# High and low halves in the head products of a stick-breaking attention, and another order of the turned rows between two layers

## The diff under test

From 256 columns on, a head's scores and its products with the values are three fp32r products of halves in place of one fp32 product; those of 128 columns, and the small ones of the streams, stay fp32. ScalarE makes the high halves of keys and queries, and a separate fp32 copy of the first 128 keys. VectorE makes their low halves, both halves of the values, and those of the turned weights except the high half of one bank, which ScalarE makes. New tiles hold the halves; two of them lie where the fp32 copies were. Between the layers, the orders of the three engines are changed: key units 0 and 1 for row tile 0 now lie ahead of the turn of tile 2, and those of tile 1 ahead of the turn of tile 3; VectorE makes the low halves of the first turned rows ahead of a normalisation and a residual row, and some output rows and splits change places.

```diff
--- before.py
+++ after.py
@@ -46,6 +46,7 @@
 PARAMS_AT = (4, 6, 8, 10, 12)
 SINES, POWERS = 13, (15, 17)
 WL_AT = 114816
+FA_AT = 137536
 EARLY = 16768
 
 
@@ -1112,6 +1113,18 @@
         KR, VR, KTB, QR, QZB, ZM, TP, RL, WQ, WT, MASK, OS, WZ, OST = place(
             [(13, P), (13, P), (13, P), (2, TOK), (2, P), (3, 512), (3, 512), (3, 512), (3, 512), (3, 512), (3, 512), (TOK,), (2, P), (P,)])
         assert EARLY == 39 * P + 2 * TOK + 2 * P + 18 * 512 + TOK + 3 * P
+        AT = FA_AT + 4 * (EARLY + 2 * MEMW)
+        VH = nc.alloc_sbuf_tensor_at("VH", [P, 3, P], F32R, offset=AT)
+        VL = nc.alloc_sbuf_tensor_at("VL", [P, 3, P], F32R, offset=AT + 12 * P)
+        WTL = nc.alloc_sbuf_tensor_at("WTL", [P, 9 * P], F32R, offset=AT + 24 * P)
+        WTH = nc.alloc_sbuf_tensor_at("WTH", [P, 3, 512], F32R, offset=FA_AT + 4 * (39 * P + 2 * TOK + 2 * P + 12 * 512))
+        LOW_AT = (0, 4 * P, 7 * P)
+        AT = AT + 60 * P
+        KH = nc.alloc_sbuf_tensor_at("KH", [P, 4 * P], F32R, offset=FA_AT + 4 * 26 * P)
+        KL = nc.alloc_sbuf_tensor_at("KL", [P, 4 * P], F32R, offset=AT)
+        QH = nc.alloc_sbuf_tensor_at("QH", [P, 4 * P], F32R, offset=AT + 16 * P)
+        QL = nc.alloc_sbuf_tensor_at("QL", [P, 4 * P], F32R, offset=AT + 32 * P)
+        KF, = place([(P,)], at=EARLY + 2 * MEMW + 27 * P)
         s_q, s_qz, s_kr, s_vr = sem("q_rows"), sem("q_padded"), sem("k_rows"), sem("v_rows")
         s_kt, s_kte, s_z, s_zm = sem("k_turned"), sem("k_copied"), sem("z_ready"), sem("z_masked")
         s_ab, s_t, s_rl, s_e = sem("magnitudes"), sem("softplus_tail"), sem("positive_part"), sem("exponent_ready")
@@ -1156,15 +1169,22 @@
                     ins.then_inc(s_kt, 1)
 
             def scores():
-                pe.wait_ge(s_kte, h * 4 + 4)
+                pe.wait_ge(s_kte, h * 5 + 5)
                 pe.wait_ge(s_q, i * 16 + 16)
                 pe.wait_ge(s_qz, h + 1)
-                keys = KTB[:].rearrange("p j m -> p (j m)")
                 kw = dict(stop=True, skip_group_check=True)
-                pe.matmul(PS[:, 4, :], QR[:, r, 3 * P:4 * P], keys[:, 0:4 * P], start=True, **kw).then_inc(s_z, 1)
-                pe.matmul(PS[:, 5, 0:3 * P], QR[:, r, 2 * P:3 * P], keys[:, 0:3 * P], start=True, **kw)
-                pe.matmul(PS[:, 5, 3 * P:], QR[:, r, 0:P], keys[:, 0:P], start=False, **kw).then_inc(s_z, 1)
-                pe.matmul(PS[:, 6, 0:2 * P], QR[:, r, P:2 * P], keys[:, 0:2 * P], start=True, **kw)
+
+                def split_scores(bank, t):
+                    n = t * P + P
+                    qh, ql = QH[:, t * P:t * P + P], QL[:, t * P:t * P + P]
+                    pe.matmul(PS[:, bank, 0:n], qh, KH[:, 0:n], start=True, **kw)
+                    pe.matmul(PS[:, bank, 0:n], qh, KL[:, 0:n], start=False, **kw)
+                    return pe.matmul(PS[:, bank, 0:n], ql, KH[:, 0:n], start=False, **kw)
+
+                split_scores(4, 3).then_inc(s_z, 1)
+                split_scores(5, 2)
+                pe.matmul(PS[:, 5, 3 * P:], QR[:, r, 0:P], KF[:], start=False, **kw).then_inc(s_z, 1)
+                split_scores(6, 1)
                 pe.matmul(PS[:, 6, 3 * P:], QR[:, r, SEQ:TOK], KTB[:, 4, :], start=False, **kw)
                 for a in range(2):
                     for m in range(4):
@@ -1185,9 +1205,13 @@
                 pe.wait_ge(s_oe, h * 3 + 3)
                 pe.wait_ge(s_vr, h * 48 + 48)
                 kw = dict(skip_group_check=True)
-                pe.matmul(PS[:, 7, :], VR[:, 0, :], WT[:, 0, :], start=True, stop=False, **kw)
-                pe.matmul(PS[:, 7, P:], VR[:, 1, :], WT[:, 1, 0:3 * P], start=False, stop=False, **kw)
-                pe.matmul(PS[:, 7, 2 * P:], VR[:, 2, :], WT[:, 2, 0:2 * P], start=False, stop=False, **kw)
+                for kb in range(3):
+                    n = 512 - kb * P
+                    vh, vl = VH[:, kb, :], VL[:, kb, :]
+                    wh, wl = WTH[:, kb, 0:n], WTL[:, LOW_AT[kb]:LOW_AT[kb] + n]
+                    pe.matmul(PS[:, 7, kb * P:], vh, wh, start=(kb == 0), stop=False, **kw)
+                    pe.matmul(PS[:, 7, kb * P:], vh, wl, start=False, stop=False, **kw)
+                    pe.matmul(PS[:, 7, kb * P:], vl, wh, start=False, stop=False, **kw)
                 pe.matmul(PS[:, 7, 3 * P:], VR[:, 3, :], WT[:, 2, 2 * P:3 * P], start=False, stop=True, **kw).then_inc(s_o, 1)
                 pe.matmul(PS[:, 4, 0:P], WT[:, 1, 3 * P:], VR[:, 4, :], start=True, stop=False, **kw)
                 for a in range(2):
@@ -1269,11 +1293,13 @@
 
             def turn():
                 act.wait_ge(s_kt, h * 4 + 5)
-                act.activation(KTB[:, 0:4, :], PS[:, 4, :].rearrange("p (j m) -> p j m", m=P), ACT.Copy).then_inc(s_kte, 1)
+                act.activation(KF[:], PS[:, 4, 0:P], ACT.Copy)
+                act.activation(KH[:], PS[:, 4, :], ACT.Copy).then_inc(s_kte, 1)
                 act.wait_ge(s_kt, h * 4 + 8)
                 act.activation(KTB[:, 12, :], PS[:, 7, 0:P], ACT.Copy).then_inc(s_kte, 1)
                 act.wait_ge(s_q, i * 16 + 16)
                 act.wait_ge(s_zero, 9)
+                act.activation(QH[:, P:], QR[:, r, P:4 * P], ACT.Copy)
                 for a in range(2):
                     src = QR[:, r, SEQ:TOK].rearrange("p (m a i) -> p a m i", a=2, i=DSEQ)[:, a]
                     ins = act.activation(QZB[:, a, :].rearrange("p (m a i) -> p a m i", a=2, i=DSEQ)[:, a], src, ACT.Copy)
@@ -1302,7 +1328,8 @@
             def copy_weights():
                 act.wait_ge(s_wt, h + 1)
                 act.wait_ge(s_zero, 5)
-                act.activation(WT[:, 2, 0:3 * P], PS[:, 6, 0:3 * P], ACT.Copy)
+                act.activation(WTH[:, 2, 0:2 * P], PS[:, 6, 0:2 * P], ACT.Copy)
+                act.activation(WT[:, 2, 2 * P:3 * P], PS[:, 6, 2 * P:3 * P], ACT.Copy)
                 past = PS[:, 6, 3 * P:].rearrange("p (m a i) -> p a m i", a=2, i=DSEQ)
                 for a in range(2):
                     ins = act.activation(WZ[:, a, :].rearrange("p (m a i) -> p a m i", a=2, i=DSEQ)[:, a], past[:, a], ACT.Copy)
@@ -1326,6 +1353,10 @@
                 for x in range(1, 3):
                     dve.wait_ge(s_kt, h * 4 + 5 + x)
                     dve.tensor_copy(KTB[:, 4 * x:4 * x + 4, :], PS[:, 4 + x, :].rearrange("p (j m) -> p j m", m=P)).then_inc(s_kte, 1)
+                dve.wait_ge(s_kte, h * 5 + 4)
+                dve.tensor_tensor(KL[:], PS[:, 4, :], KH[:].bitcast(F32), ALU.subtract)
+                dve.wait_ge(s_qz, h + 1)
+                dve.tensor_tensor(QL[:, P:], QR[:, r, P:4 * P], QH[:, P:].bitcast(F32), ALU.subtract).then_inc(s_kte, 1)
 
             def later_sums():
                 for x in range(3):
@@ -1343,9 +1374,19 @@
                     dve.tensor_tensor(ZM[:, x, :], ZM[:, x, :], TP[:, x, :], ALU.subtract).then_inc(s_e, 1)
 
             def copy_weights():
+                dve.wait_ge(s_vr, h * 48 + 48)
+                mine(dve.tensor_copy(VH[:], VR[:, 0:3, :]))
+                mine.wait()
+                dve.tensor_tensor(VL[:], VR[:, 0:3, :], VH[:].bitcast(F32), ALU.subtract)
                 dve.wait_ge(s_wt, h + 1)
-                dve.tensor_copy(WT[:, 0, :], PS[:, 4, :])
-                dve.tensor_copy(WT[:, 1, :], PS[:, 5, :]).then_inc(s_wte, 1)
+                mine(dve.tensor_copy(WTH[:, 0, :], PS[:, 4, :]))
+                mine(dve.tensor_copy(WTH[:, 1, 0:3 * P], PS[:, 5, 0:3 * P]))
+                dve.tensor_copy(WT[:, 1, 3 * P:], PS[:, 5, 3 * P:])
+                mine.wait()
+                dve.tensor_tensor(WTL[:, 0:4 * P], PS[:, 4, :], WTH[:, 0, :].bitcast(F32), ALU.subtract)
+                dve.tensor_tensor(WTL[:, 4 * P:7 * P], PS[:, 5, 0:3 * P], WTH[:, 1, 0:3 * P].bitcast(F32), ALU.subtract)
+                dve.wait_ge(s_wte, h * 2 + 1)
+                dve.tensor_tensor(WTL[:, 7 * P:9 * P], PS[:, 6, 0:2 * P], WTH[:, 2, 0:2 * P].bitcast(F32), ALU.subtract).then_inc(s_wte, 1)
 
             return turn, later_sums, copy_weights
 
@@ -1714,19 +1755,20 @@
                 pe.wait_ge(s_xl, 28 + 4 * t + 4)
 
             last_chunk(phases["out_a"], x1_between)
-            turn_x1(pe, 2)
             ph = phases["kv"]
 
             def kv_unit(k, only):
                 unit_moving(pe, ph, ph.first + k, k, 0, NT, ready=x1_copied if k == 0 else None, only=only)
 
-            for tiles in ((0, 1), (2,), (3,)):
-                for k in range(2 if 0 in tiles else 3):
-                    kv_unit(k, tiles)
-                if 0 in tiles:
-                    turn_x1(pe, 3)
-                if 2 in tiles:
-                    kv_unit(2, (0, 1))
+            for t in range(2):
+                for k in range(2):
+                    kv_unit(k, (t,))
+                turn_x1(pe, t + 2)
+            for k in range(3):
+                kv_unit(k, (2,))
+            kv_unit(2, (0, 1))
+            for k in range(3):
+                kv_unit(k, (3,))
             turn_x1(pe, NT - 1)
             kv_unit(3, (0, 1))
```

(28 more changed lines are left out.)

## The computation

```python
def stick_breaking_attention(q, k, v, q_offset):            # per block of 128 queries
    z = jnp.einsum('bqhd,bkhd->bhqk', q_blk, k).astype(jnp.float32) * scale
    causal = k_pos[None, :] < q_pos[:, None]
    log_keep = jnp.where(causal, jax.nn.log_sigmoid(-z), 0.0)
    later = lax.cumsum(log_keep, axis=3, reverse=True) - log_keep
    w = jnp.where(causal, jnp.exp(jax.nn.log_sigmoid(z) + later), 0.0)
    return jnp.einsum('bhqk,bkhd->bqhd', w.astype(v.dtype), v)

def layer_a(...):                                            # layer 1
    ...
    out = jnp.concatenate([a_out, m_out], axis=-1) @ w_out
    return x + rms_norm(out, g_post), h_last

def shared_kv(x, g_kv, w_kv):
    kv = rms_norm(x, g_kv) @ w_kv

def layer_b(...):                                            # layer 2
    hn = rms_norm(x, g_pre)
    q, gate, mq, mg = _split_proj(hn @ w_in)
    o = stick_breaking_attention(q, k_all, v_all, q_offset)
    b_out = o.reshape(bsz, l, MIX_WIDTH) * jax.nn.silu(gate)
    ...
    out = jnp.concatenate([b_out, m_out], axis=-1) @ w_out
    return x + rms_norm(out, g_post)
```

## Baseline

| what | value |
|---|---|
| median of 3 runs | 2217.78 us (2217.68 to 2220.92) |
| the profiled execution, its time | 2218.32 us |
| its span | 2216.6 us |
| PE busy | 2181.2 us, 98% |
| DVE busy | 1103.6 us, 50% |
| ACT busy | 877.4 us, 40% |
| POOL busy | 321.3 us, 14% |
| shares of the chain that ended last | PE 80%, DVE 12%, issue 3%, ACT 2%, DMA 2%, POOL 1% |
| granted TensorE clock, mean | 0.996 |

### One profiled run, no edit

One profiled execution on the slowest core, in us unless ns is written; L12 is line 12 of the kernel. 1 busy time (PEld: TensorE's weight loads), 2 busy tenths in 40 slices (PEclk: granted clock), 3 DMA queues, 4 the chain that ended last, 5 costly groups with the idle time before them and its releaser, 6 DMA issues.

```text
span 2216.6 us, 33417 instructions
## 1 busy us (share of the span) xinstructions
PE 2181.2 (98%) x12452; PEld 1855.1 (84%) x12452; DVE 1103.6 (50%) x1874; ACT 877.4 (40%) x1665; POOL 321.3 (14%) x476
## 2 busy tenths in 40 slices
PE   8999999999999999999999999999999999999998
PEld 7788888888888998887888888888888888988887
DVE  5658889888745453224522222345444444653223
ACT  5543332333455352223322222456565654542221
POOL 1621202211101000002100000122121312010000
PEclk9999999999999999999999999999999999999999
DMA  7723434434644334223333333444444445554224
GB/s 271 242 79 110 113 107 110 124 101 117 235 131 147 110 106 176 76 76 114 140 103 100 115 99 100 145 148 134 135 140 141 130 136 180 166 162 171 76 76 152
DMA packets 177398, 293.38 MB, mean 132 GB/s; under 512 B 25476, under 2 KB 105008, under 8 KB 174000
## 3 DMA queue, kind: packets, MB, share of 16 engines
q1 hardware_dynamic: 133872, 164.57, 24.5%
q0 software_dynamic: 24448, 87.68, 12.8%
q10 hardware_dynamic: 19008, 40.18, 5.3%
HBM read 243.09 MB, written 48.61 MB: 132 GB/s over the span
## 4 chain that ended last, share of the span: by engine, by line
PE 80%; DVE 12%; issue 3%; ACT 2%; DMA 2%; POOL 1%; DVEq 0%; ACTq 0%; SPq 0%; POOLq 0%
PE PS L1501 11%; PE PS L1503 11%; PE PS L1502 11%; PE PS L208 10%; PE PS L209 10%; PE PS L210 10%; DVE WL L190 2%; PE PS L1463 2%; PE PS L1465 2%; PE PS L1464 2%; PE PS L822 1%; DVE FA L653 1%; DVE FA L649 1%; DVE FA L644 1%; DVE FA L646 1%
## 5 line engine op out<-in xcount | busy, mean ns | idle before, releaser
L190 DVE SCALAR_TENSOR_TENSOR WL<-RAW,vec,WH 128x256 fp32r<-128x256 f32 (+1 forms) x608 | 281.2, 522 | 488.3 <-ACT WH L176 483.8
L208 PE MATMUL PS<-XH,WH 128*128 128x512 f32 (+1 forms) x1408 | 522.4, 371 | 1.2 <-DVE EST L2224 1.2
L209 PE MATMUL PS<-XL,WH 128*128 128x512 f32 (+1 forms) x1408 | 511.1, 363 | 0.0
L210 PE MATMUL PS<-XH,WL 128*128 128x512 f32 (+1 forms) x1408 | 510.4, 362 | 0.0
L1501 PE MATMUL PS<-WH,XH 128*128 128x512 f32 x1168 | 456.6, 391 | 4.5 <-DVE WL L185 3.4
L1502 PE MATMUL PS<-WL,XH 128*128 128x512 f32 x1168 | 455.1, 390 | 0.0
L1503 PE MATMUL PS<-WH,XL 128*128 128x512 f32 x1168 | 455.1, 390 | 0.0
L176 ACT ACTIVATE WH<-RAW,vec 128x256 fp32r<-128x256 f32 (+1 forms) x608 | 281.6, 533 | 334.9 <-DMA RAW<-in_w_kv_dram 167.1
L185 DVE TENSOR_TENSOR WL<-RAW,WH 128x1024 fp32r<-128x1024 f32 (+1 forms) x120 | 144.0, 1206 | 322.8 <-ACT WH L172 322.5
L210 PEld LDWEIGHTS PS<-XH,WL 128*128 128x128 f32 x1408 | 264.4, 188 | 38.0
L208 PEld LDWEIGHTS PS<-XH,WH 128*128 128x128 f32 x1408 | 264.9, 188 | 35.2 <-issue 1.8
(11 more groups left out here) (315 smaller groups left out, 2309.0 us busy)
## 6 DMA issues: line engine op xcount, KB each, us to landing
RAW<-in_w_in_a_dram SPq DMA_DIRECT2D x64, 512.0 KB, 4.3
RAW<-in_w_in_b_dram SPq DMA_DIRECT2D x64, 512.0 KB, 3.8
RAW<-in_w_kv_dram SPq DMA_DIRECT2D x48, 512.0 KB, 3.8
RAW<-in_w_out_a_dram SPq DMA_DIRECT2D x32, 512.0 KB, 3.7
RAW<-in_w_out_b_dram SPq DMA_DIRECT2D x32, 512.0 KB, 3.8
scratch_in_a<-EST ACTq DMA_DIRECT2D x32, 320.0 KB, 4.0
RAW<-in_w_glu_dram SPq DMA_DIRECT2D x24, 384.0 KB, 3.3
scratch_in_b<-EST ACTq DMA_DIRECT2D x26, 320.0 KB, 3.5
```

What stands on the lines that cost most here:

```text
L190: ins = eng.scalar_tensor_tensor(out=wview(WL, slot, ph)[:, kt, :], in0=wview(RAW, slot, ph)[:, kt, :], scalar=vec[:, g:g + 1], in1=wview( ...
L208: pe.matmul(acc, wh, xh, start=first, stop=False)
L209: pe.matmul(acc, wh, xl, start=False, stop=False)
L210: return pe.matmul(acc, wl, xh, start=False, stop=last)
```

## Expected

The prediction took TensorE, busy for 98% of the span, to set the end. Heads 8.4 us plus turns 3 us made 11.4 us off 2217.8, so 2206.4 us, between 2200 and 2213.

## Timing with the edit

About level: a run takes 0.36% less time than it did.

The changed kernel takes 2211.48 us (median of 6 runs, 2209.96 to 2213.47) against 2218.77 us of before on the same chip: ratio 0.9964, 95% interval 0.9954 to 0.9975, 7.3 us less. 2206.4 was forecast, in a range of 2200 to 2213.

What follows compares the result with a forecast made beforehand.

Steps and rivals of the forecast that it cites:

- the heads: Scores and values of the twelve heads: halves in place of fp32 products take 0.7 us off a head, 8.4 us in all.
- the turns: Turned rows between the layers: of 8.2 us lost there, the new order takes 3 us off, not 8.
- The products: Head products: three of halves cost 0.66 us against 0.86 at 512 columns; 0.20, 0.15 and 0.10 come off at 512, 384, 256.
- the deduction: In the heads' scores: 0.9 us a head lowered to 0.7, since TensorE goes to fp32 and back once more.
- VectorE's extra work: Between turned weights and values: halves of 2,176 columns take VectorE 2.9 us and fit in 3.48 us, with little to spare.
- The rival: Every head: VectorE's halves come 2.1 us late, TensorE waits 25 us in all, time 2231 us; chance of slower 0.04.

## Looking back

### Why the forecast was right on the heads and wrong on the turns

The main cause of the measured gain is the heads. With the halves in the head products alone, the kernel took 2212.50 us against 2219.16 of before (ratio 0.9975, interval 0.9966 to 0.9984); with the new order of the turned rows alone, 2218.10, ratio 0.9997 (0.9988 to 1.0006), which is no change that can be measured. The stretch of the twelve heads is 437.3 us with fp32 products and 429.0 with halves, whichever order the turns have.

**The products.** The forecast priced an fp32 product of 512 columns at 0.86 us and three of halves at 0.66, scaled that to 384 and 256 columns for 0.9 us a head, and took 0.7 after a deduction for going to fp32 and back in the scores: 8.4 us for twelve heads. The stretch of the heads fell by 8.3 us, 0.69 a head. The mechanism was right, and so was the size, but by luck in its last step: the reason for the deduction does not show. The values, where TensorE does not go back to fp32 among the halves, save 0.35 us a head, and the scores, where it does, 0.36. The first product of halves behind an fp32 one does take 0.21 us in place of 0.11, but the fp32 one takes 0.14 in place of 0.22. What was missing instead in both is that a product of halves took up to 0.23 us and not 0.22: three cost 0.69 to 0.70 at 512 columns, so 0.16 to 0.17 came off and not 0.20, and at 384 columns 0.10 to 0.12 and not 0.15. The Trainium skill says of true FP32, on the page FP8 and Floating Point Precision, section TensorE Precision Notes, that it takes four passes through the array. The trace agrees nearly: 0.86 us is 3.7 times the 0.23 of one product of halves. Three products of halves save a little under a fifth here, 0.35 of the 1.94 us of the fp32 products of 512, 384 and 256 columns.

**VectorE's extra work.** The forecast gave it 2.9 us for the halves of the turned weights, in 3.48 us until the values start. It took 2.74 and ended 0.74 us ahead; TensorE waited for no halves of the values or weights. The halves for the scores were not priced in the same way, and there the forecast missed 0.6 us: at the first head the query rows arrive late, ScalarE waits 2.03 us for them, and TensorE waits 0.59 us for the low halves of the queries. The other eleven heads do not wait.

**The turns.** Here the step failed that counted on 3 us. It went wrong twice. First, the two late turns of 3.65 us in the kernel before were put down to lost waiting time like the waits ahead of them; in fact TensorE's granted clock was 0.50 in them, after it had idled for 4 us, and nearly half of their time is the clock's. The Trainium skill has these two levels, 1.2 and 2.4 GHz, on the page TensorE: Matmul & The Clock Gate, section What's actually happening; the trace agrees, with 3.65 us at a granted clock of 0.50 against 1.91 at 1.00 for the same 16 blocks. Second, and this decided the outcome, only VectorE's own steps were named as what TensorE would wait for next, and the 3 us were not worked out from rows. In the changed kernel TensorE waited 2.09, 2.07 and 2.54 us for the low halves of the first three key units, 6.7 us in place of the 8.2 lost before; its stretch from the last output chunk to the last turn went from 61.2 to 59.9 us, 1.3 instead of 3. With the new order alone even this was gone: 61.2, with waits of 6.5 us and the clock at half behind the last of them. Behind two of the three waits stood a transfer: the second key unit's weights took 7.28 us to land beside the 1 MB stores of layer 1's rows, and the last row tile of the inputs was asked for only at 1060.26 us (1052.64 in the kernel before), since GpSimd's request stands behind the fourth root of the rows, whose squares ScalarE now makes later. With the stores moved behind the last root and that tile asked for earlier, only the first wait stayed, the stretch fell to 54.6 us and the kernel to 2206.52 us (ratio to before 0.9945, interval 0.9928 to 0.9961). The Trainium skill's page DMA: Bandwidth & Descriptors, section Queues, rings and completion order, says that a DMA engine goes round the queues that have work; a load then shares the engines with a store of another queue. The runs agree: without these stores the median landing of the four key units' loads was 5.0 us instead of 7.4. In the kernel before, with the same stores but other times, it was 5.4.

**The sum.** Between the two profiled executions it reads: heads -8.3, turns -1.3, up to the first scores +0.8 (0.6 of it the wait for the queries), behind the heads +0.5, and +1.1 ahead of all that is changed, together -7.2. The forecast had -11.4. Of the 4.2 us between, 1.7 are the turns, 0.8 the stretch ahead of the first scores, 0.6 the parts behind the heads with the 0.1 of the heads themselves, and 1.1 the spread at the start. That the time still fell inside the forecast's range rests on the heads' term.

**The rival.** That VectorE would be late by 2.1 us in every head did not happen; no head but the first shows a wait, and that one is for the halves of the queries.

### What to carry to other kernels

Where TensorE is the limit, three products of halves in place of one fp32 product saved a little under a fifth of its time here, from 256 columns on (0.16 to 0.17 of 0.86 us at 512 columns). Price this from start to start over the whole group of products, since a first product that takes longer can stand behind one that takes less, and check for each use whether the halves can be ready, the first round with cold inputs included. When an order of work is changed, follow each new first consumer back to the load behind it: here, taking away two waits showed three others, and behind two of them stood transfers, a store and a load, that GpSimd had asked for. Read the granted clock of a stretch before explaining why an operation is slow in it.

### What was not expected of the hardware

A short idle time of TensorE cost more time through the clock in some executions, and not in others. Waits of 2.09 and 2.07 us, 1.7 us of work between them, left the clock at 1.00 in the changed kernel. In the kernel with the last row tile asked for earlier, it was at 0.50 from just behind the wait of 2.07 us, through a second one of 1.64, until about 1064 us. With the new order of the turns alone it fell at the third wait, of 2.32 us.

The same happens behind the heads. The memory attention has one wait of TensorE on VectorE there, 1.29 us in the kernel before and 1.87 in the changed one, with the clock at 1.00 after it. With the heads' halves alone it is 1.97 us, and the windows of that kernel show the clock fall:

```profile
1942.60:1944.60 2.00, 0.03 (x3) 0.04 (x4) 1.80 (x4) 0.46 (x2) 0.00 (x0) 1.00 0.91 318
1944.60:1948.00 3.40, 3.40 (x23) 2.99 (x24) 1.61 (x4) 0.60 (x1) 0.70 (x1) 0.71 0.00 0
1948.00:1952.00 4.00, 4.00 (x29) 3.26 (x29) 2.09 (x4) 1.33 (x2) 0.79 (x1) 0.82 0.32 131
```

From the heads to the end this execution lost 2.4 us against the kernel before, 0.7 of it by the longer wait and some 1.7 by the clock (an estimate from 0.71 over 3.4 us and 0.82 over 4 us). The wait is 1.8 to 2.0 us in all five kernels with halves, and 1.3 in the two without. In these five VectorE also waits, some 8 us earlier, 0.69 to 1.50 us for a row of gates from memory, and in the other two it does not; the work behind this row in its list starts later. Why this load lands later with the shorter heads stays open.
